# Attention scores over 128 rows: zero-filled key tiles, and query tiles of two heads used whole

## The edit

The keys of each 64-column head get a tile of 128 partitions of their own, with zeros in the half that belongs to the other head. The score then multiplies the whole query tile, which holds two heads, with that key tile. VectorE fills the zero halves once and copies each half of a transposed key pair to its own tile. A scratch area of one norm moves to make room.

```diff
@@ -194,6 +194,9 @@
         S_D = [at(82.5 + 1.625 * k, 386) for k in range(3)]
         PT_D = [at(87.5 + 1.5 * k, 384) for k in range(2)]
         LQ = at(126, 256)
+        NORM_JUNK = at(90.5, QR)
+        K_LOW, K_HIGH = TT_D[:, 8:16], at(115.5, 8, T)
+        KR_LOW, KR_HIGH = TT[:, 20], at(25, T)
         X2 = at(26.5, 2, D)
         JUNK2 = at(94.5, 2, W)
         REP = at(17, 2, P)
@@ -249,6 +252,7 @@
         COS3, SIN3 = at(76.75, 2, 64), at(77.25, 2, 64)
         BAND = at(78, 384)
         SQ3, ROT3 = at(80, 2, 512), at(84, 2, 512)
+        KZ3 = at(88, AKV, 2, T)
         S_3 = [at(114 + 1.625 * k, 386) for k in range(3)]
         PT_3 = [at(119 + 1.5 * k, 384) for k in range(2)]
         COSQ, SINQ = at(122, 2, 64), at(122.5, 2, 64)
@@ -473,24 +477,21 @@
 
 
         def mla_unit(h):
-            r = slice(64 * (h % 2), 64 * (h % 2) + 64)
-            return dict(qk=[(TT[:, h], TT[:, 12 + h]), (TT[r, 8 + h // 2], TT[r, 20])],
+            return dict(qk=[(TT[:, h], TT[:, 12 + h]), (TT[:, 8 + h // 2], KR_HIGH if h % 2 else KR_LOW)],
                         v=[KV[:, t, h * 256 + 128:h * 256 + 256] for t in range(2)],
                         o=[O1[:, t, h * 128:h * 128 + 128] for t in range(2)], add=False, vd=128, sink=None,
                         norm=None)
 
         def diff_unit(u):
             h, w = u // 2, u % 2
-            r = slice(64 * w, 64 * w + 64)
-            return dict(qk=[(TT_D[r, h], TT_D[r, 8 + h])],
+            return dict(qk=[(TT_D[:, h], (K_HIGH if w else K_LOW)[:, h])],
                         v=[DD[:, t, 2048 + h * 128:2048 + h * 128 + 128] for t in range(2)],
                         o=[O_D[:, t, h * 128:h * 128 + 128] for t in range(2)], add=w == 1, vd=128, sink=None,
                         norm=None)
 
         def swa_unit(h):
-            r = slice(64 * (h % 2), 64 * (h % 2) + 64)
             g = h // (AH // AKV)
-            return dict(qk=[(T3[r, h // 2], T3[r, 16 + g])],
+            return dict(qk=[(T3[:, h // 2], KZ3[:, g, h % 2])],
                         v=[P3[:, t, 2304 + g * 64:2304 + g * 64 + 64] for t in range(2)],
                         o=[O3[:, t, h * 64:h * 64 + 64] for t in range(2)], add=False, vd=64, sink=h,
                         norm=[RS3[:, 36 * t + h:36 * t + h + 1] for t in range(2)])
@@ -1165,7 +1166,7 @@
                 plain_pair("w_oa", 2)
                 plain_pair("w_oa", 3)
 
-            at_junk = JUNK
+            at_junk = NORM_JUNK
             act.wait_ge(norm_in, 1)
             split(0, width=640, parts=1)
             act.wait_ge(gains_ready, 1)
@@ -1553,6 +1554,13 @@
                 dve.wait_ge(norm_root, roots.next())
                 done(dve.reciprocal(dst, root[:, 0:2]))
 
+            def turn_halves(low, high, cols):
+
+                n = turns.next()
+                dve.wait_ge(turned, n)
+                dve.tensor_copy(low, bank[4 + n % 2][0:64, 0:cols])
+                dve.tensor_copy(high, bank[4 + n % 2][64:128, 0:cols]).then_inc(turn_out, 1)
+
             def turn_take(name, dst, j):
 
                 k = len(pairs(name)[j])
@@ -1720,6 +1728,10 @@
                                            ALU.add))
                     dve.sem_inc(act_in, 1)
                     dve.sem_inc(norm_in, 2)
+                if slot == 13:
+                    dve.memset(K_LOW[64:128].rearrange("p a b -> p (a b)"), 0.0)
+                if slot == 14:
+                    done(dve.memset(K_HIGH[0:64].rearrange("p a b -> p (a b)"), 0.0))
                 if slot == 15:
                     dve.wait_ge(act_out, gives.next())
                     done(dve.tensor_tensor(lam[:, 0:1], lam[:, 3:4], lam[:, 2:3], ALU.subtract))
@@ -1731,7 +1743,12 @@
                 if slot == 24:
                     norm(CQV[:, :, 832:1344], CQV[:, :, 832:1344], G_CKV, ask=False)
                 if 17 <= slot < 25:
-                    turn_take("diff", TT_D, slot - 17)
+                    j = slot - 17
+                    if j < 4:
+                        turn_take("diff", TT_D, j)
+                    else:
+                        turn_halves(K_LOW[0:64, 2 * j - 8:2 * j - 6].rearrange("p a b -> p (a b)"),
+                                    K_HIGH[64:128, 2 * j - 8:2 * j - 6].rearrange("p a b -> p (a b)"), 2 * T)
 
                 if slot >= 26:
                     u, odd = divmod(slot - 26, 2)
@@ -1800,6 +1817,8 @@
                         rope(heads(CQV[:, t, 768:832], 1),
                              [KR2[:, t, 64 * w:64 * w + 64].unsqueeze(1) for w in range(2)], 1, 64, COS[:, t],
                              SIN[:, t], O1[:, 0])
+                    dve.memset(KR_LOW[64:128, :], 0.0)
+                    done(dve.memset(KR_HIGH[0:64, :], 0.0))
                 if slot in (1, 2):
                     t = slot - 1
                     q = heads(QM[:, t], 8)[:, :, 128:192]
@@ -1807,7 +1826,11 @@
                 if slot == 3:
                     ready()
                 if 5 <= slot < 16:
-                    turn_take("mla", TT, slot - 5)
+                    j = slot - 5
+                    if j < 10:
+                        turn_take("mla", TT, j)
+                    else:
+                        turn_halves(KR_LOW[0:64, :], KR_HIGH[64:128, :], T)
 
             def take_b(c, i, t, acc):
 
@@ -2230,6 +2253,12 @@
 
                 n = qk_turns.next()
                 dve.wait_ge(qk_turned, n)
+                if j >= 8:
+                    g = 2 * (j - 8)
+                    k = bank[7][:, :].rearrange("p (g t) -> p g t", g=2)
+                    dve.tensor_copy(KZ3[0:64, g:g + 2, 0], k[0:64])
+                    dve.tensor_copy(KZ3[64:128, g:g + 2, 1], k[64:128]).then_inc(qk_taken, 1)
+                    return
                 dve.tensor_copy(T3[:, 2 * j:2 * j + 2].rearrange("p a b -> p (a b)"), bank[7][:, :]).then_inc(qk_taken, 1)
 
             def turned_half(v, rot, sin, n):
@@ -2260,6 +2289,9 @@
                         ins = dve.tensor_tensor(sin[:, :, 32:64], SIN3[:, :, 32:64],
                                                 g2[:, :, 0:32].to_broadcast([P, 2, 32]), ALU.mult)
                     done(ins)
+                if slot == 7:
+                    dve.memset(KZ3[64:128, :, 0], 0.0)
+                    done(dve.memset(KZ3[0:64, :, 1], 0.0))
                 if slot == 9:
                     dve.wait_ge(sq_ready, 2)
                     for t in range(2):
```

## The program it belongs to

```python
# latent attention: 8 heads; q and k of a head are 128 plain + 64 rotary columns,
# the 64 rotary columns of k are shared by all heads
sc = jnp.einsum('bqhd,bkhd->bhqk', q, k) * 192 ** -0.5        # causal softmax, then p @ v
# differential attention: 8 heads, two maps each over 64 columns, values of 128
p = _causal_probs(q1, k1, blk, 64 ** -0.5) - lam * _causal_probs(q2, k2, blk, 64 ** -0.5)
# sliding window: 32 query heads and 4 key heads of 64 columns, window 128, one sink per head
scores = jnp.einsum('bnihgd,bnjhd->bnhgij', qb, kb) * 64 ** -0.5
```

## The kernel as it stood

| | |
|---|---|
| median of 3 runs | 3107.28 us (3105.11 to 3108.09) |
| the profiled execution's own time, and its span | 3105.93 us, 3103.9 us |
| TensorE matmul busy | 3052.5 us (98%) |
| VectorE busy | 2024.4 us (65%) |
| ScalarE busy | 1501.4 us (48%) |
| granted TensorE clock, mean | 0.997 of full speed |
| 280 to 400 us, differential units: TensorE, VectorE, ScalarE busy | 120.00, 79.56, 60.78 us of 120 |
| 528 to 552 us, latent units: TensorE, VectorE, ScalarE busy | 23.43, 15.01, 9.65 us of 24 |
| score matmuls of 64x128 and 64x256 | 112 and 112 instructions, mean 322 and 384 ns |
| score matmuls of 128x128 and 128x256 | 16 and 16 instructions, mean 287 and 431 ns |

### One profiled run, no edit

One profiled execution on the slowest core, in us unless ns is written; L12 is line 12 of the kernel. 1 busy time (PEld: TensorE's weight loads), 2 busy tenths in 40 slices (PEclk: granted clock), 3 DMA queues, 4 the chain that ended last, 5 costly groups with the idle time before them and its releaser, 6 DMA issues.

```text
span 3103.9 us, 44769 instructions
## 1 busy us (share of the span) xinstructions
PE 3052.5 (98%) x14773; PEld 2493.2 (80%) x14773; DVE 2024.4 (65%) x3615; ACT 1501.4 (48%) x2443; POOL 567.7 (18%) x341
## 2 busy tenths in 40 slices
PE   7999999999999999999999999999999999999998
PEld 6888787788888888888877777777778888877787
DVE  4567677656877777655555555555576676568864
ACT  4445464455545454544444444444464445556553
POOL 1000000000088878887000000000000000000000
PEclk9999999999999999999999999999999999999999
DMA  6877554466577777776666666676666555653355
GB/s 227 251 258 241 166 163 142 159 187 206 170 183 180 182 183 183 182 185 189 222 224 210 209 206 213 209 231 202 187 191 192 176 170 177 198 167 122 110 157 167
DMA packets 197194, 587.97 MB, mean 189 GB/s; under 512 B 54608, under 2 KB 54736, under 8 KB 195776
## 3 DMA queue, kind: packets, MB, share of 16 engines
q1 hardware_dynamic: 148688, 537.99, 55.7%
q0 software_dynamic: 48368, 48.20, 7.5%
HBM read 565.00 MB, written 21.10 MB: 189 GB/s over the span
## 4 chain that ended last, share of the span: by engine, by line
PE 57%; DVE 1%; issue 0%; ACT 0%; POOL 0%; DVEq 0%; ACTq 0%
PE bank L884 8%; PE bank L589 8%; PE bank L886 8%; PE bank L885 8%; PE bank L591 8%; PE bank L590 8%; PE bank L814 6%; PE bank L815 3%; PE bank L654 1%; PE bank L559 1%; PE bank L666 0%; DVE lo L1464 0%; PE bank L676 0%; PE bank L677 0%; PE bank L675 0%
## 5 line engine op out<-in xcount | busy, mean ns | idle before, releaser
L1464 DVE TENSOR_TENSOR lo<-raw,hi 128x512 fp32r<-128x512 f32 (+2 forms) x1530 | 1313.6, 870 | 930.6 <-ACT hi L1047 920.1
L1047 ACT ACTIVATE hi<-raw 128x512 fp32r<-128x512 f32 (+2 forms) x1530 | 1181.7, 775 | 1482.4 <-PE bank L591 638.4
L814 PE MATMUL bank<-xt,hi 128*128 128x512 f32 x2304 | 818.8, 399 | 5.5 <-DVE lo L1464 4.8
L589 PE MATMUL bank<-hi,xt 128*128 128x512 f32 (+1 forms) x1924 | 768.2, 399 | 13.9 <-DVE lo L1464 13.6
L591 PE MATMUL bank<-hi,xt 128*128 128x512 f32 (+1 forms) x1924 | 751.4, 391 | 0.0
L590 PE MATMUL bank<-lo,xt 128*128 128x512 f32 (+1 forms) x1924 | 749.8, 390 | 0.0
L815 PE MATMUL bank<-xt,lo 128*128 128x256 f32 x2304 | 645.2, 280 | 0.0
L435 POOL DMA_INDIRECT gates_scratch<-picked,place x256 | 507.6, 1983 | 257.2 <-DVE picked L1961 148.9
L814 PEld LDWEIGHTS bank<-xt,hi 128*128 128x128 f32 x2304 | 432.2, 188 | 123.0 <-issue 18.8
L589 PEld LDWEIGHTS bank<-hi,xt 128*128 128x128 f32 x1924 | 363.7, 189 | 96.6 <-issue 21.8
L815 PEld LDWEIGHTS bank<-xt,lo 128*128 128x128 f32 x2304 | 434.9, 189 | 0.0
(11 more groups left out here) (215 smaller groups left out, 1657.8 us busy)
## 6 DMA issues: line engine op xcount, KB each, us to landing
raw<-in_w_u SPq DMA_DIRECT2D x256, 512.0 KB, 3.6
raw<-in_w_v SPq DMA_DIRECT2D x256, 512.0 KB, 3.6
raw<-in_w_ein SPq DMA_DIRECT2D x128, 512.0 KB, 4.0
raw<-in_w_oin SPq DMA_DIRECT2D x72, 512.0 KB, 3.6
raw<-in_w_att SPq DMA_DIRECT2D x64, 512.0 KB, 4.3
raw<-in_w_gate SPq DMA_DIRECT2D x64, 512.0 KB, 3.8
gates_scratch<-u_low POOLq DMA_DIRECT2D x16, 1024.0 KB, 7.6
raw<-in_w_out SPq DMA_DIRECT2D x32, 512.0 KB, 3.9
```

Source lines behind the costliest of these rows:

```text
L589: pe.matmul(acc, xh, h_[:, s], start=first, stop=False)
L814: pe.matmul(acc[:, :], h_[:, s], xt[:, tile].rearrange("p w t -> p (w t)"), start=first, stop=False)
L1047: act.activation(hi[d][:, c], raw[s][:, c], ACT.Copy).then_inc(hi_ready, 2 // parts)
L1464: dve.tensor_tensor(lo[d][:, c], raw[s][:, c], hi[d][:, c].bitcast(F32), ALU.subtract)\
```

## Expected

The prediction took the tensor engine to bound the kernel at all three changed places. Its terms, 5.9 + 8.5 + 5.0 - 1, summed to a gain of 18.4 us, so 3089 us, range 3083 to 3097.

## Measured

About level: a run takes 0.46% less time than it did.

The changed kernel takes 3091.86 us (median of 5 runs, 3089.97 to 3093.70) against 3107.28 us before: 15.4 us less, a ratio of 0.9954 with a 95% interval of 0.9942 to 0.9966. That is inside the forecast range of 3083 to 3097 us, and 3.0 us less gain than the 18.4 us forecast.

A forecast was written before the change was run, and what follows sets the result against it.

The forecast's parts named there:

- a 64-row score costs 1.05 us and a full-row one 0.68: Differential-attention score on the tensor engine: full rows cut its cost from 1.05 to 0.68 us, a gain of 0.37.
- 16 differential units bring 5.9 us: Differential attention: sixteen units, each score gaining 0.37 us, together give 5.9 us.
- the latent stage brings 5.0 us: Latent attention: a unit takes 1.36 us at the full-row rate instead of 1.99, so eight units gain 5.0 us.
- the sliding-window stage brings 8.5 of 11.8 us: Sliding-window attention: 32 units gain up to 11.8 us, of which 8 to 9 count, as VectorE is busy 122.84 of 145.00.
- the split weights: Sliding-window stage: VectorE makes these weights and the tensor engine waits for them, so 8 to 9 of 11.8 us arrive.
- the added work of VectorE: Six memsets and doubled copies of the key tiles on VectorE: most fall into slack, at a loss of perhaps 1 us.
- the change between number types: Rival for slow 64-row matmuls: the type switch stays, added vector work stalls the split, about 3109 us; within 0.2% 0.05, slower 0.02.

## Afterwards

### Why the prediction was right in its main step, and which terms it missed

The main cause of the measured 15.4 us: a score over 64 rows stood between matmuls over 128 rows, and at each change of the row count TensorE did not load the next weights ahead, at 0.17 to 0.2 us a change. With full rows a differential score fell from 1.05 to 0.65 us and a latent one, which changes rows four times, from 1.99 to 1.32. With the new key tiles kept and only the rows of the score put back to 64, the kernel took 3109.45 us against 3106.26 of the kernel before: nothing of the gain was left. With each 64-row differential score issued twice, the copy cost 0.65 us, no more than a full-row score; with the latent products reordered so that rows change twice instead of four times, a score took 1.60 us instead of 1.99. So the cost belongs to the change, not to the 64 rows; the forecast had read the cost from the rows of the profile and left its reason open. The Trainium skill, "TensorEngine Tiling (Array Packing)", Tiling Modes, says that a change of tiling mode drains TensorE. The trace fits this, with 0.17 to 0.2 us for each change of rows and a weight load that starts with its matmul instead of 0.23 us ahead; no row here shows the mode itself.

- That a 64-row score costs 1.05 us and a full-row one 0.68: right; it measured 0.65.
- That 16 differential units bring 5.9 us: right; the stage from its first score to the transposes behind it is 6.15 us shorter.
- That the latent stage brings 5.0 us, all that TensorE saves: this step was mis-sized. Eight scores saved 0.67 us each, 5.4 in all, but the stage is only 3.4 us shorter. TensorE, quicker, now waits for ScalarE's copies of the transposed probabilities: 0.79 and 2.08 us where one wait of 1.58 stood. The queue of its weight loads waits 4.1 us for these copies instead of 1.8, enough for the missing 2.0; that is read from the waits, and no run removes them. The forecast took a stage in which TensorE was 98% busy (23.43 of 24 us) as bound by it alone, and did not ask how soon the chain from the score over VectorE's maximum and ScalarE's exponential to that copy would follow.
- That the sliding-window stage brings 8.5 of 11.8 us, as VectorE is nearly full: right in kind, mis-sized, and by another wait. The bound was 0.33 us a unit (4.74 to 4.41 us), 10.2 for the 31 steps from first to last score, where a differential score gains 0.40. Here transposes come directly behind the score and not a weight matmul; that this makes the difference is not shown. The stage is 6.5 us shorter from first to last score. What held it back was not the split weights, which the forecast named and for which TensorE has no listed wait in the stage, but the maximum on VectorE whose end frees the one score bank: TensorE's load queue waited 5.9 us for it instead of 2.1. With VectorE relieved of the queries' rotary step in both kernels the same stage gained 9.9 us and that wait was 1.1.
- That the added work of VectorE costs about 1 us: too small, by the best reading. The kernel with the new tiles and 64-row scores was 3 us slower than before, with an interval from 0 to 5.9, and its trace shows 0.8 us between the differential and the latent units and 2.05 us ahead of the sliding-window units. There TensorE waits 4.00 us instead of 3.31 for VectorE, which copies each transposed key pair in two halves instead of once.
- That the cost might be the change between number types: refuted, since the scores kept their type and the cost went.

The first two mis-sized terms, 5.0 for 3.4 and 8.5 for 6.5, account for 3.6 us, a little over the 3.0 us by which the forecast gain was too large. Between the two profiled executions VectorE's term takes another 1.0: the stretches ahead of the three attentions are 2.0 us longer in all. There the stages of attention and their surroundings explain 14.1 us of 15.9; the other 1.9 lie in the last stretch, which the change does not touch, and come mostly from the granted clock. That part of the agreement is luck.

### What to carry to other kernels

In a stream of full-row matmuls, a short one over half the rows cost 0.40 us beyond its columns here, for the two changes of rows at its beginning and its end; zero rows in one operand remove that and cost no columns, if the tile with zeros is built once and used often. Where half-row matmuls cannot be avoided, put them next to each other. And when the engine that bounds a stage is made quicker, price the second chain of the stage, with its buffers, before the whole saving is counted: here two stages in which TensorE was busy for 98 and over 99% of the time kept about 63% of what TensorE saved (3.4 of 5.4 us, 6.5 of 10.2 us). Look also where the signal stands that frees a buffer: here it came 0.6 us behind the last read, and what an earlier one would give was not tried.

### What the runs showed of the hardware that was not expected

After a pause of 2.06 us ahead of the last product the granted clock fell in six of the seven profiled executions, one of each kernel; only the changed kernel kept it, after the same pause. Windows of 10 us over it, the kernel before (stretch, its us, busy us of TensorE, of its weight loads, of VectorE, ScalarE and GpSimd, granted clock, DMA share, GB/s):

```profile
3002.00:3012.00 10.00, 7.93 (x29) 6.07 (x28) 5.93 (x9) 4.40 (x7) 0.00 (x0) 0.83 0.38 132
```

the changed kernel:

```profile
2987.60:2997.60 10.00, 7.94 (x36) 6.24 (x35) 6.67 (x10) 5.03 (x8) 0.00 (x0) 1.00 0.41 139
```

TensorE is busy as long in both, but does 36 matmuls instead of 29 in the window. From the last sliding-window score to the last weight matmul it took 145.5 us after the change and 147.4 before, with 147.2 in the changed kernel without the rotary step, 147.4 in the kernel before without it. The changed kernel without the rotary step was again at 0.83 in this window, so this part of the profiled gain is not the change's. It also lost the clock in the latent stage, after the same wait of 2.08 us that the changed kernel has:

```profile
547.20:551.20 4.00, 3.10 (x17) 2.72 (x16) 2.15 (x7) 0.90 (x2) 0.70 (x1) 0.70 0.00 0
```

and its latent stage took 27.2 us to the first output matmul instead of 25.9, though nothing differs in it. The lower level of the two is 1.2 GHz: a value product's two instructions take 0.42 us there instead of 0.22. The Trainium skill, "TensorE: Matmul & The Clock Gate", Part 1, says of the start of a kernel that the number of matmuls at the lower clock varies between runs. These executions fit that away from the start: code that no change touches kept the clock in one of them and lost it in the others. A change that adds a pause to TensorE, as this one did at the end of the latent units, may pay for it a second time in some executions.
